# Encoder layer on 8 cores: weights laid out by unit and cast straight into on-chip buffers, a fourth weight buffer, conditioning by rows, gate and tables moved

## The chip, the cores and the metric

One Trainium2 chip. The same program runs on its eight cores, each on its own tokens, without exchange between them. The metric is device microseconds of the slowest core. On each core TensorE multiplies into eight PSUM banks, VectorE, ScalarE and GpSimd do the rest, and SP, ScalarE and GpSimd each issue transfers from a queue of their own, in program order.

## What is computed

One layer on ten sequences of 8192 tokens (10,240 tokens a core, in 20 blocks of 512). `c` is a conditioning vector per sequence. The reference, cut:

```python
ada = silu(c) @ w_ada + b_ada                  # 3 x 1024 columns
shift, scale, gate = split(ada, 3)
h = rms_norm(x, g_pre) * (1 + scale) + shift
qa, ka, va, za, qb, kb, vb, zb, ga, gb = split(h @ w_in)      # 5376 columns
oa = neighbourhood_attention(qa, ka, va, rpb) * silu(za)      # 8 heads, 8 x 16 grid window
ob = sliding_window_attention(qb, kb, vb, sink) * silu(zb)    # 8 heads on 2 kv heads, |t-s| <= 128
merged = sigmoid(ga) * (oa @ w_pa) + sigmoid(gb) * (ob @ w_pb)
out = x + gate * rms_norm(merged @ w_out, g_post)
```

## The kernel before

The weights come as float32 and are used as bf16. They form 17 units, loaded in whole: QA, KA, QB, KVB, VA, ZA, ZB, eight H units (128 columns each of ga, gb and the two projections) and OUT0, OUT1. Each is cast once by GpSimd transfers from `w_in`, `w_pa`, `w_pb`, `w_out` into the DRAM tensor `win_bf`, which has rows of 512 columns, 1 KB each (line 1015). SP loads a unit from there into one of the `NW = 3` buffers `wbuf` (line 1105) whenever the unit three places earlier has been used up. 17 loads make a block.

A function `work_order` writes one list of work items by hand-made rules, and all engines walk through the same list, each doing its share of an item. Items are norms of a tile (`NS` on ScalarE and GpSimd, `NC` on ScalarE), loads of x tiles (`X`, from ScalarE's queue), transposes with modulation (`T`), products by the kind of their weights (`KA`, `VA`, `KB`, `VB`, `QA`, `QB`, `Z`, `G`, `P`, `Y`), score steps (`qk`), value steps (`pv`), and the building of the bias and mask tables (`tables`). Products go through four PSUM banks `MM` in turn; ScalarE or VectorE frees a bank by copying it out. `h` transposed stands in `hT`, three groups of 512 tokens.

The start runs so. SP loads small inputs, the constants `cst` (1.28 MB), then `w_ada` in twelve chunks of 1 MB through three places that lie in `hT` (line 1123). GpSimd issues the casts of KA, VA, KVB and QA at once. ScalarE and GpSimd norm the four x tiles of group 0. TensorE makes shift and scale with `w_ada` as the stationary operand, 8 columns at a time (line 602), copied by VectorE (line 919), then the gate with 512 columns (line 611). The transposes of group 0 follow (line 513), ScalarE modulates into `hT` (line 716), keys (line 487), values (line 480) and the shared keys and values; then group 1 the same way, QA of block 0 (line 497), and the tables: `tables` takes exponentials on ScalarE (lines 676, 679) and multiplies on VectorE (lines 879 to 894). After group 1's norms GpSimd issues all other casts, 51 transfers, in one go. Block k then does its scores (lines 543, 550) and values (lines 578, 589), with products of other blocks between them; the H and OUT products of block k-1 belong to block k, so block 0 has none. VectorE weighs the exponentials with the tables (lines 814 to 826).

Of the kernel before, what the change touches and what calls it, by code (L numbers as in the profile page):

```python
# [12 lines left out]
D_IN = 5376  # L13
# [5 lines left out]
NW = 3  # L19
# [5 lines left out]
N_CST = 2496  # L25
# [57 lines left out]
def work_order(n_tb):  # L83
    order = []
    order += norm_items(0) + four("T", 0) + norm_items(1) + four("KA", 0) + four("VA", 0) + [("KB", 0), ("VB", 0)]
    order += four("T", 1) + four("KA", 1) + four("VA", 1) + [("KB", 1), ("VB", 1)] + four("QA", 0)
    order.append(("tables",))
    order += [("X", 2, 0), ("X", 2, 1)]
    lagging = []
# [22 lines left out]
    for k in range(n_tb):  # L112
# [3 lines left out]
        hs = h_items(k - 1) if k > 0 else []  # L116
# [76 lines left out]
FILLS = ("T", "KA", "KB", "VB", "VA", "QA", "QB", "Z", "G", "P", "Y", "turn")  # L193
# [97 lines left out]
def build(n_tb):  # L291
# [18 lines left out]
    w_in = din("w_in", [D, D_IN])  # L310
    w_pa = din("w_pa", [512, D])
    w_pb = din("w_pb", [512, D])
    w_out = din("w_out", [D, D])
    sink = din("sink", [128, 8])
    rpbx = din("rpbx", [128, 4, 1024])
    cst = din("cst", [128, N_CST])
    ind = din("ind", [128, 2])
    y = nc.dram_tensor("y", [n_own * 128, D], F32, kind="ExternalOutput").ap()
    win_bf = nc.dram_tensor("win_bf", [len(UNITS), 128, 8, 512], BF16).ap()
    ggd = nc.dram_tensor("ggd", [8, D], F32).ap()  # L320
    win_r = w_in.rearrange("(kc p) c -> p kc c", p=128)
# [14 lines left out]
    wbuf = sb("wbuf", [128, NW, 8, 512], BF16)  # L336
# [28 lines left out]
    idb = sb("idb", [128, 128], BF16)  # L365

# [46 lines left out]
    def x_index(j, t):  # L413
        return 4 * j + t
# [19 lines left out]
    def emptied(item):  # L434
# [832 lines left out]
```

## Time and profile before

| | us |
|---|---|
| median of 3 runs | 2780.53 |
| lowest, highest | 2770.33, 2781.55 |
| the profiled execution | 2780.29 |
| its span on the slowest core (core 6) | 2778.4 |
| spans of the eight cores | 2735.8 to 2778.4 |
| first product of conditioning, first score of block 0, of block 1 | 40.3, 197.4, 315.1 |

The span runs from the first to the last instruction of a core. Starts in the rows are counted from its beginning. A piece of TensorE's list that reads "x8" is eight matmuls in a row; in brackets stands how long the engine was idle ahead of it, and what ended that. A float32 matmul appears as two records.

### The profile page before, as it was taken

Reading aid. Unit: us, or ns where it says so; the run is one execution under the profiler, and the core shown is the slowest. Engines: PE = TensorE matmul, PEld = TensorE weight load, DVE = VectorE, ACT = ScalarE, POOL = GpSimd, SP = SyncE. Lnnn points to the kernel's source line nnn. Section 1 sums busy time; section 2 is a strip of 40 time slices with the busy share of each in tenths; the row PEclk is TensorE's granted clock in tenths of the full one; section 3 lists DMA queues with packets and bytes.
Section 4 is the critical chain, followed back from the end, with each engine's and each line's share of the span. In section 5 each row is a group of like instructions: output and inputs, shape, how many; then the busy total and the mean of one; then the engine's idle time right before and its main releaser. Section 6 shows DMA issues by size and latency. Waiting matters only on the chain.

```text
span 2778.4 us, 58072 instructions; the slowest of 8 cores (2735.8 to 2778.4 us)
## 1 busy us (share of the span) xinstructions
PE 2571.7 (93%) x18924; PEld 1403.3 (51%) x19240; DVE 1461.0 (53%) x2803; ACT 1346.6 (48%) x2188; POOL 470.1 (17%) x703
## 2 busy tenths in 40 slices
PE   3866999999999999999999999999999999999997
PEld 3633455555455564555554555645555545546443
DVE  0025445556664555566554565645556565555673
ACT  1144454554554555555555554545555554555442
POOL 1041011121211111121212111111212121111122
PEclk9976899999999999999999999999999999999999
DMA  9699546463645555463645545464636454554554
GB/s 179 197 136 156 141 153 186 147 194 135 206 156 188 168 161 185 154 204 134 219 154 193 170 167 180 148 194 146 197 133 213 150 188 154 174 183 141 171 159 148
DMA packets 300174, 469.72 MB, mean 169 GB/s; under 512 B 44120, under 2 KB 244824, under 8 KB 279280
## 3 DMA queue, kind: packets, MB, share of 16 engines
q1 hardware_dynamic: 223024, 322.84, 36.0%
q0 software_dynamic: 64768, 99.10, 15.2%
q10 hardware_dynamic: 12096, 44.05, 4.6%
q8 instruction: 169, 2.77, 0.4%
q14 instruction: 117, 0.96, 0.1%
HBM read 439.18 MB, written 57.18 MB: 179 GB/s over the span
## 4 chain that ended last, share of the span: by engine, by line
PE 74%; DMA 11%; issue 6%; ACT 3%; DVE 3%; POOL 3%; SPq 1%; ACTq 0%; DVEq 0%; POOLq 0%
PE MM L497 26%; PE MM L502 12%; PE MM L652 10%; PE MM L480 9%; DMA y<-xr 6%; PE MM L487 4%; PE S L543 3%; PE OB L578 3%; DMA wbuf<-win_bf 3%; DMA hT<-w_ada 2%; PE S L550 2%; ACT PT L765 2%; PE OB L602 1%; PE MM L513 1%; POOL win_bf L1015 1%
## 5 line engine op out<-in xcount | busy, mean ns | idle before, releaser
L497 PE MATMUL MM<-hT,wbuf 128*128 128x512 bf16 x3446 | 843.2, 386 | 37.0 <-DMA wbuf<-win_bf 18.9
L765 ACT ACTIVATE PT<-S 128x1024 bf16<-128x1024 f32 (+1 forms) x560 | 539.4, 963 | 281.3 <-PE S L550 161.4
L497 PEld LDWEIGHTS MM<-hT,wbuf 128*128 128x128 bf16 x3584 | 327.6, 99 | 407.0 <-issue 100.2
L743 ACT ACTIVATE th<-MM 128x512 f32<-128x512 f32 x480 | 289.1, 602 | 470.0 <-PE MM L497 329.7
L502 PE MATMUL MM<-hT,wbuf 128*128 128x256 bf16 x3072 | 373.1, 275 | 16.8 <-DMA wbuf<-win_bf 10.6
L502 PEld LDWEIGHTS MM<-hT,wbuf 128*128 128x128 bf16 x3072 | 291.0, 99 | 72.0 <-issue 34.5
L1073 POOL TENSOR_TENSOR mT<-m 128x512 bf16<-128x512 f32 x160 | 203.6, 1272 | 649.4 <-DVE m L968 590.6
L480 PE MATMUL MM<-wbuf,mT 128*128 128x512 bf16 x1222 | 295.7, 379 | 7.5 <-POOL mT L1073 2.6
L652 PE MATMUL MM<-oT,wbuf 128*128 128x512 bf16 x1203 | 295.4, 379 | 6.3 <-issue 3.0
L802 DVE TENSOR_TENSOR PT<-PT,TS 128x1024 bf16<-128x1024 bf16 x230 | 166.0, 722 | 246.1 <-ACT PT L765 245.8
L968 DVE SCALAR_TENSOR_TENSOR m<-th,MM 128x512 f32<-128x512 f32 x320 | 214.4, 684 | 107.2 <-PE MM L652 104.9
L826 DVE TENSOR_TENSOR PT<-PT,TN 128x768 bf16<-128x768 bf16 (+1 forms) x160 | 111.3, 696 | 250.4 <-ACT PT L765 250.1
L487 PE MATMUL MM<-hT,wbuf 128*128 128x512 bf16 x819 | 199.1, 388 | 11.1 <-ACT hT L716 9.9
L480 PEld LDWEIGHTS MM<-wbuf,mT 128*128 128x128 bf16 x1280 | 114.5, 98 | 135.6 <-issue 20.4
L753 ACT ACTIVATE ysq<-MM 128x512 bf16<-128x512 f32 x160 | 95.5, 597 | 168.6 <-PE MM L480 163.9
L652 PEld LDWEIGHTS MM<-oT,wbuf 128*128 128x128 bf16 x1280 | 112.0, 98 | 125.9 <-issue 17.3
L716 ACT ACTIVATE hT<-MM,mod 128x512 bf16<-128x512 bf16 (+1 forms) x200 | 128.5, 743 | 83.5 <-PE MM L513 83.5
L480 PE MATMUL MM<-wbuf,hT 128*128 128x512 bf16 x650 | 157.4, 391 | 12.2 <-ACT KA L730 10.7
L578 PEld LDWEIGHTS OB<-VA,PT 128*128 128x128 bf16 x2560 | 123.7, 99 | 83.6 <-issue 32.1
L578 PE MATMUL OB<-VA,PT 128*128 128x65 bf16 x2560 | 136.0, 195 | 25.1 <-DVE oabS L845 12.2
L959 DVE SCALAR_TENSOR_TENSOR sz<-th,MM 128x512 bf16<-128x512 f32 x160 | 109.6, 685 | 80.1 <-ACT th L743 79.0
L822 DVE SCALAR_TENSOR_TENSOR PT<-PT,small,TN 128x768 bf16<-128x768 bf16 (+1 forms) x80 | 96.1, 1201 | 103.1 <-ACT PT L765 102.9
(86 smaller groups left out, 2518.7 us busy)
## 6 DMA issues: line engine op xcount, KB each, us to landing
wbuf<-win_bf SPq DMA_DIRECT2D x160, 1024.0 KB, 5.4
wbuf<-win_bf SPq DMA_DIRECT2D x160, 768.0 KB, 6.3
xs<-xe ACTq DMA_DIRECT2D x84, 512.0 KB, 5.1
xr<-xe POOLq DMA_DIRECT2D x80, 512.0 KB, 5.1
y<-xr POOLq DMA_DIRECT2D x80, 512.0 KB, 5.9
hT<-w_ada SPq DMA_DIRECT2D x12, 1024.0 KB, 7.1
wbuf<-win_bf SPq DMA_DIRECT2D x20, 512.0 KB, 4.4
win_bf<-w_in POOLq DMA_DIRECT2D x5, 1024.0 KB, 34.2
```

Of the source, the lines that this page charges most:

```text
L480: m = e.matmul(bank[:, :], lhsT=lhs(kc), rhs=wbuf[:, ws, kc, :], start=(kc == 0), stop=(kc == 7))
L487: m = e.matmul(bank[:, :], lhsT=wbuf[:, ws, kc, c0:c0 + 128], rhs=hT[:, kc, o:o + 512], start=(kc == 0), stop=(kc == 7))
L497: m = e.matmul(bank[:, :], lhsT=wbuf[:, ws, kc, c0:c0 + 128], rhs=hT[:, kc, o:o + 512], start=(kc == 0), stop=(kc == 7))
L502: m = e.matmul(bank[:, a:a + 256], lhsT=wbuf[:, ws, kc, c0:c0 + 128], rhs=block_tokens(k, kc, a, a + 256), start=(kc == 0), stop=(kc == 7))
L578: m = e.matmul(OB[u % 2][:, j * 65:(j + 1) * 65], lhsT=pt[:, (j % 2) * 2 + j // 2, q:q + 128], rhs=VA[:, (k + g) % 2, b, 4 * x + j, :], st ...
L652: m = e.matmul(bank[:, :], lhsT=wbuf[:, ws, pi * 4 + c, 256:384], rhs=oT[:, k % 2, pi * 4 + c, :], start=(c == 0), stop=(c == 3))
L716: e.activation(out=hT[:, kc, o + a:o + b], in_=bank[:, kc2 * 512 + a:kc2 * 512 + b], func=AF.Identity, scale=mod[:, 0, kc, s:s + 1], bias= ...
L743: e.activation(out=th[:, i % 2, :], in_=bank[:, :], func=AF.Tanh, scale=0.5).then_inc(s_th, 1)
L765: e.activation(out=pt, in_=sc, func=AF.Exp).then_inc(s_exp, 1)
L802: e.tensor_tensor(out=pt, in0=pt, in1=TS[:, y, :], op=ALU.mult).then_inc(s_p, 1)
L968: e.scalar_tensor_tensor(out=m12[:, pi, :], in0=th[:, i % 2, :], scalar=1.0, in1=bank[:, :], op0=ALU.add, op1=ALU.mult).then_inc(s_m, 1)
L1073: e.tensor_tensor(out=mT[:, fc, :], in0=m12[:, 0, :], in1=m12[:, 1, :], op=ALU.add).then_inc(s_mT, 1)
```

## The change

It has eight parts.

1. The host hands each unit as one array `w_<unit>` of 128 rows in the order in which it is used, so that a row of a unit of 512 columns has 16 KB. The bf16 copies are one DRAM tensor a unit, rows of 8 KB (6 KB for H, 4 KB for KVB).
2. The seven units KA, VA, KVB, QA, QB, ZA, ZB are cast straight into `wbuf` (`load_direct`, GpSimd), used from there, and stored by SP to DRAM for later blocks. H and OUT units are still cast from DRAM to DRAM, ten transfers in place of 34.
3. KA is cast at the start; VA, KVB and QA once five of eight `w_ada` chunks are used; QB, ZA, ZB when the unit four places earlier is used up, and H and OUT behind ZB.
4. `NW` is 4.
5. Conditioning takes `w_ada` in eight chunks of 128 rows by 2048 columns, as the moving operand with silu(c) as the stationary one: 32 matmuls of 512 columns into four banks at once, copied as rows and turned by 16 small matmuls (8 rows by 128 columns).
6. The gate's 1024 columns are loaded behind QA's store (eight transfers of 0.5 MB) and become two items `gate` in block 0, each eight float32 matmuls of 512 columns.
7. Both groups are normed first; the transposes of group 0 stand behind chunk 3 of conditioning. Then `T`, `KA` of group 0, of group 1, values of both, shared keys and values of both.
8. The tables are cut in seven parts that stand between the products of values; their inputs (constants, 0.8 MB, and `rpbx`, 2 MB) are loaded behind the stores of KA, VA and KVB. On VectorE and ScalarE part i of 0 to 3 is one quarter of the grid table, 4 to 6 one third of the window table.

```diff
-NW = 3
+DIRECT = ("KA", "VA", "KVB", "QA", "QB", "ZA", "ZB")
+NW = 4
...
-    order += norm_items(0) + four("T", 0) + norm_items(1) + four("KA", 0) + four("VA", 0) + [("KB", 0), ("VB", 0)]
-    order += four("T", 1) + four("KA", 1) + four("VA", 1) + [("KB", 1), ("VB", 1)] + four("QA", 0)
-    order.append(("tables",))
+    order += norm_items(0) + norm_items(1) + four("T", 0) + four("KA", 0) + four("T", 1) + four("KA", 1)
     order += [("X", 2, 0), ("X", 2, 1)]
+    va = four("VA", 0) + four("VA", 1)
+    for i in range(7):
+        order += va[i:i + 1] + [("tables", i)]
+    order += va[7:] + [("KB", 0), ("VB", 0), ("KB", 1), ("VB", 1)] + four("QA", 0)
...
-        hs = h_items(k - 1) if k > 0 else []
+        hs = h_items(k - 1) if k > 0 else [("gate", 0, 0), ("gate", 0, 1)]
...
+        for kc in range(8):
+            e.wait_ge(d_wst[kc % 3], 16 * (kc // 3 + 1))
+            for c in range(4):
+                m = e.matmul(ada_bank[c], lhsT=siluT[:, kc, :], rhs=wst[:, kc % 3, c * 512:(c + 1) * 512],
+                             start=(kc == 0), stop=(kc == 7))
+                if kc == 7 or c == 3:
+                    m.then_inc(s_adamm, 1)
+            if kc == 3:
+                e.wait_ge(s_idb, 1)
+                for q in range(4):
+                    transposes(("T", 0, q))
...
+        def load_direct(j):
+            nm = units[j][0]
+            if j >= NW:
+                e.wait_ge(s_fill, C.unit_end[units[j - NW]])
+                e.wait_ge(d_cv[units[j - NW][0]], 16)
+            e.dma_start(out=wbuf[:, j % NW, 0:8 * U_W[nm]], in_=w_unit[nm]).then_inc(d_wc[nm], 16)
...
+            if item == ("T", 0, 0):
+                e.wait_ge(s_adamm, 5)
+                for j in range(1, NW):
+                    load_direct(j)
...
+            if C.fill.get(item) in after:
+                j = after[C.fill[item]]
+                load_direct(j)
+                if j == n_direct - 1:
+                    for nm in UNITS:
+                        if nm not in DIRECT:
+                            e.dma_start(out=w_bf[nm], in_=w_unit[nm]).then_inc(d_cv[nm], 16)
...
+        for j in range(3):
             load_unit(j)
+        e.dma_start(out=cb[:, 0:N_CB], in_=cst[:, N_CA:N_CA + N_CB]).then_inc(d_rp, 16)
         for o in range(4):
             e.dma_start(out=rp[o], in_=rpbx[:, o, :]).then_inc(d_rp, 16)
+        load_unit(3)
+        for kc in range(8):
+            e.dma_start(out=gst[kc], in_=wada_r[:, kc, 2048:3072]).then_inc(d_gst, 16)
```

On TensorE the end of conditioning before: the last 8-column products, the gate's (line 611) and the transposes of group 0 (line 513).

```order
L602 MATMUL OB<-TN,hT 128x8 [waits ada]
L602 MATMUL OB<-TN,hT 128x8 x7
L611 MATMUL OB<-hT,TN 8x512 [waits ada,d_wst2]
L611 MATMUL OB<-hT,TN 8x512 x3
L611 MATMUL OB<-hT,TN 8x512 [waits d_wst0]
L611 MATMUL OB<-hT,TN 8x512 x3
L611 MATMUL OB<-hT,TN 8x512 [waits d_wst1]
L611 MATMUL OB<-hT,TN 8x512 x3
L611 MATMUL OB<-hT,TN 8x512 [waits d_wst2]
L611 MATMUL OB<-hT,TN 8x512 x3
L513 MATMUL MM<-idb,xn 128x128 [waits idb,xn]
L513 MATMUL MM<-idb,xn 128x128 x7
```

The same engine now, from chunk 2 to chunk 4 of conditioning (line 612; four matmuls each), with the transposes (line 528) between:

```order
L612 MATMUL S<-hT,siluT 8x512 [waits d_wst0]
L612 MATMUL S<-hT,siluT 8x512
L612 MATMUL OB<-hT,siluT 8x512 x2
L528 MATMUL MM<-idb,xn 128x128 [waits idb,xn]
L528 MATMUL MM<-idb,xn 128x128 x7
L528 MATMUL MM<-idb,xn 128x128 [waits xn]
L528 MATMUL MM<-idb,xn 128x128 x7
L528 MATMUL MM<-idb,xn 128x128 [waits xn]
L528 MATMUL MM<-idb,xn 128x128 x7
L528 MATMUL MM<-idb,xn 128x128 [waits xn]
L528 MATMUL MM<-idb,xn 128x128 x7
L612 MATMUL S<-hT,siluT 8x512 [waits d_wst1]
```

The gate's products are gone from here, and the transposes have moved ahead of the last four chunks. Behind the chunks stand 16 matmuls of line 622, then the keys of group 0.

On GpSimd before, from the last norm of group 1 on: the first of the 51 late casts.

```order
L1058 TENSOR_SCALAR small<-small 128x1 [waits ssq]
L1061 TENSOR_TENSOR small<-small 128x1 [waits ms]
L1015 DMA win_bf<-w_in 1024x1x512
L1015 DMA win_bf<-w_in 1024x1x64 x8
L1015 DMA win_bf<-w_in 1024x1x512
L1015 DMA win_bf<-w_in 1024x1x128 x2
L1015 DMA win_bf<-w_pa 128x4x128
L1015 DMA win_bf<-w_pb 128x4x128
```

And now: the last norm of group 1, the three casts that wait for conditioning (`adamm`), three that wait for a used-up unit (`fill`), the H and OUT casts, and the first norm of group 2.

```order
L1067 TENSOR_SCALAR small<-small 128x1 [waits ssq]
L1070 TENSOR_TENSOR small<-small 128x1 [waits ms]
L1042 DMA wbuf<-w_VA 128x4096 [waits adamm]
L1042 DMA wbuf<-w_KVB 128x2048
L1042 DMA wbuf<-w_QA 128x4096
L1042 DMA wbuf<-w_QB 128x4096 [waits fill,d_cv_KA]
L1042 DMA wbuf<-w_ZA 128x4096 [waits fill,d_cv_VA]
L1042 DMA wbuf<-w_ZB 128x4096 [waits fill,d_cv_KVB]
L1103 DMA bf_H<-w_H 32x12288 x8
L1103 DMA bf_OUT<-w_OUT 32x16384 x2
L1067 TENSOR_SCALAR small<-small 128x1 [waits ssq]
```

The casts stand on one engine with the norms. In both lists the eight norm steps of groups 0 and 1 are ahead of them.

On VectorE before, from the values of group 0 to the first products of the tables (line 879):

```order
L951 CAST VA<-MM 128x8x64 [waits fill,memset] x4
L944 CAST VB<-MM 128x8x64 [waits fill,memset]
L951 CAST VA<-MM 128x8x64 [waits fill] x4
L944 CAST VB<-MM 128x8x64 [waits fill]
L879 TENSOR_TENSOR TN<-oT,xr 128x4x192 [waits texp]
L879 TENSOR_TENSOR TN<-oT,xr 128x4x256
L879 TENSOR_TENSOR TN<-oT,xr 128x4x192
L879 TENSOR_TENSOR TN<-oT,xr 128x4x192 [waits texp]
```

And now, from the first values on (values line 964; tables lines 901, 907):

```order
L964 CAST VA<-MM 128x8x64 [waits fill,memset]
L901 TENSOR_TENSOR TN<-oT,sz 128x4x192 [waits texp]
L907 TENSOR_TENSOR DN<-oT,sz 64x4x96
L901 TENSOR_TENSOR TN<-oT,sz 128x4x256
L907 TENSOR_TENSOR DN<-oT,sz 64x4x128
L901 TENSOR_TENSOR TN<-oT,sz 128x4x192
L907 TENSOR_TENSOR DN<-oT,sz 64x4x96
L964 CAST VA<-MM 128x8x64 [waits fill,memset]
L901 TENSOR_TENSOR TN<-oT,sz 128x4x192 [waits texp]
L907 TENSOR_TENSOR DN<-oT,sz 64x4x96
```

The six steps of a quarter of the table now stand between one value copy and the next, so the copies that free TensorE's banks wait behind them.

## Rows read from the trace of the kernel before

**Rows 1.** The page: span, and TensorE's busy time with its share

```profile
span 2778.4 us, 58072 instructions; the slowest of 8 cores (2735.8 to 2778.4 us)
...
PE 2571.7 (93%) x18924; PEld 1403.3 (51%) x19240; DVE 1461.0 (53%) x2803; ACT 1346.6 (48%) x2188; POOL 470.1 (17%) x703
```

**Rows 2.** Windows: busy us per engine, PEclk granted clock, DMA share, GB/s

```profile
200.00:240.00 40.00, 14.21 (x72) 5.43 (x75) 27.26 (x43) 16.73 (x41) 14.03 (x20) 0.61 1.18 160
280.00:300.00 20.00, 18.07 (x118) 7.85 (x118) 10.80 (x24) 9.73 (x14) 0.00 (x0) 0.81 0.91 173
300.00:400.00 100.00, 97.36 (x682) 46.74 (x694) 47.77 (x97) 51.31 (x73) 13.07 (x16) 0.92 0.44 144
```

**Rows 3.** TensorE in order of time: start, us, line, operation, idle before

```profile
40.31 6.97 PE L602 MATMUL OB<-TN,hT 128*128 128x8 f32 x32 [40.31 <-DMA hT<-w_ada]
...
62.26 41.10 PE L602 MATMUL OB<-TN,hT 128*128 128x8 f32 x192 [5.17 <-DMA hT<-w_ada]
...
117.13 3.59 PE L611 MATMUL OB<-hT,TN 128*8 128x512 f32 x8 [0.87 <-DMA hT<-w_ada]
...
127.57 8.85 PE L487 MATMUL MM<-hT,wbuf 128*128 128x512 bf16 x31 [4.96 <-ACT hT L716]
...
197.36 0.37 PE L543 MATMUL S<-QA,KA 64*128 64x192 bf16 x4 [1.16 <-ACT QA L724]
...
220.97 0.59 PE L578 MATMUL OB<-VA,PT 128*128 128x65 bf16 x8 [10.28 <-DVE PT L822]
...
235.41 0.61 PE L543 MATMUL S<-QA,KA 64*128 64x256 bf16 x4 [8.00 <-ACT PT L765]
...
315.12 0.50 PE L543 MATMUL S<-QA,KA 64*128 64x192 bf16 x4
```

**Rows 4.** The same of VectorE, from 177 to 220 us

```profile
177.22 0.69 DVE L951 CAST VA<-MM 128x512 bf16<-128x512 f32 x1 [16.23 <-PE MM L480]
...
198.00 5.83 DVE L879 TENSOR_TENSOR TN<-oT,xr 128x768 bf16<-128x768 f32 x6 [9.59 <-ACT oT L676]
...
219.81 1.02 DVE L822 SCALAR_TENSOR_TENSOR PT<-PT,small,TN 128x768 bf16<-128x768 bf16 x1 [0.19 <-DVE TS L894]
```

**Rows 5.** The same of ScalarE, from 32 to 233 us

```profile
32.80 1.06 ACT L698 ACTIVATE xn<-xs 128x1024 bf16<-128x1024 f32 x1 [6.61 <-DMA xs<-xe]
...
39.07 1.15 ACT L704 ACTIVATE xn<-xs,small 128x1024 bf16<-128x1024 f32 x1 [1.14 <-POOL small L1061]
...
232.72 1.15 ACT L704 ACTIVATE xn<-xs,small 128x1024 bf16<-128x1024 f32 x1 [17.26 <-POOL small L1061]
```

**Rows 6.** The same of GpSimd: one of its issue pieces, with the idle ahead

```profile
200.80 1.72 POOL L1015 DMA_DIRECT2D win_bf<-w_in  x2 [13.61 <-issue]
```

**Rows 7.** DMA queues: packets, MB, share; 0 to 150, then 150 to 300

```profile
q1 hardware_dynamic: 13392, 18.73, 42.4%
q0 software_dynamic: 4342, 3.86, 22.5%
...
q0 software_dynamic: 37656, 12.34, 87.9%
```

**Rows 8.** DMA queues from 40 to 50 us

```profile
q0 software_dynamic: 1093, 0.66, 58.7%
q1 hardware_dynamic: 1089, 1.10, 46.2%
```

**Rows 9.** DMA issues and us to landing, 50 to 60, then 80 to 100

```profile
hT<-w_ada SPq DMA_DIRECT2D x1, 1024.0 KB, 12.0
...
hT<-w_ada SPq DMA_DIRECT2D x3, 1024.0 KB, 5.8
```

**Rows 10.** TensorE's waits behind 260 us (total, times, longest), and one

```profile
PE MM L497 <- DMA wbuf<-win_bf: 18.9, 12, 2.4
...
PE MM L502 <- DMA wbuf<-win_bf: 10.6, 6, 2.5
...
448.22 2.18 PE L502 MATMUL MM<-hT,wbuf 128*128 128x256 bf16 x13 [2.51 <-DMA wbuf<-win_bf]
```

More of the change, by code:

```diff
@@ L403, in build, with weights @@
     s_ssy, s_sy, s_ry, s_t1, s_xo = (sem(n) for n in ("ssy", "sy", "ry", "t1", "xo"))
-    N_CONST = 16 * 8
-    N_TAB = 12 + 12 + 3
+    N_CONST = 16 * 6
+    tab_end = [6, 12, 18, 24, 25, 26, 27]
+    units = sorted(C.unit, key=C.unit.get)
+    direct = [j for j, (nm, k) in enumerate(units) if nm in DIRECT and nm not in [u[0] for u in units[:j]]]
+    n_direct = len(direct)
+    assert direct == list(range(n_direct))
+    def weights(ws, nm):
+        return wbuf[:, ws, 0:8 * U_W[nm]].rearrange("p (a b) -> p a b", a=8)
     def col(c, b=0):
@@ L452, in emptied @@
             return s_th, C.th[item] + 1
+        if what == "gate":
+            return s_ggrow, item[2] + 1
         if what == "P":
@@ L473, in unit_of_work, with rows, key_features @@
             j = C.unit[unit_of(item)]
-            e.wait_ge(d_wb[j % NW], 16 * (j // NW + 1))
-            return j % NW
-        def rows(item, lhs, ws):
+            if j < n_direct:
+                e.wait_ge(d_wc[units[j][0]], 16)
+            else:
+                e.wait_ge(d_wb[j % NW], 16 * sum(i % NW == j % NW for i in range(n_direct, j + 1)))
+            return weights(j % NW, units[j][0])
+        def rows(item, lhs, w):
             bank = bank_of(item)
             for kc in range(8):
-                m = e.matmul(bank[:, :], lhsT=lhs(kc), rhs=wbuf[:, ws, kc, :], start=(kc == 0), stop=(kc == 7))
+                m = e.matmul(bank[:, :], lhsT=lhs(kc), rhs=w[:, kc, :], start=(kc == 0), stop=(kc == 7))
             m.then_inc(s_fill, 1)
-        def key_features(item, ws, c0):
+        def key_features(item, w, c0):
             bank = bank_of(item)
@@ L617, in pe_prog @@
             if what == "T":
-                transposes(item)
+                if k > 0:
+                    transposes(item)
+            elif what == "gate":
+                if item[2] == 0:
+                    e.wait_ge(d_gst, 16 * 8)
+                bank = bank_of(item)
+                for kc in range(8):
+                    m = e.matmul(bank[0:8, :], lhsT=siluT[:, kc, :], rhs=gst[kc][:, item[2] * 512:(item[2] + 1) * 512],
+                                 start=(kc == 0), stop=(kc == 7))
+                m.then_inc(s_fill, 1)
             elif what == "KA":
@@ L696, in act_prog @@
                 n = x_index(k, t)
+                if k == 1 and t == 0:
+                    e.wait_ge(s_fill, C.fill["T", 0, 3] + 1)
                 e.wait_ge(d_x[n % 2], 16 * (n // 2 + 1))
@@ L1041, in load_xr @@
                 e.dma_start(out=xr[:, i % NXR, :], in_=xe[(i + 2) * 128:(i + 3) * 128, :]).then_inc(d_xr[i % NXR], 16)
[L1043 to L1046 removed]
+        load_direct(0)
+        after = {C.unit_end[units[j - NW]] - 1: j for j in range(NW, n_direct)}
         e.memset(small[:, SM_MH:SM_MH + 1], -0.5).then_inc(s_memset, 1)
@@ L1132, in sp_prog @@
+        e.wait_ge(s_tab, tab_end[3])
+        e.dma_start(out=gp8[:, 0, :], in_=b_gate8).then_inc(d_gp8, 16)
+        e.dma_start(out=gp8[:, 1, :], in_=g_post8).then_inc(d_gp8, 16)
+        for j in range(4, len(units)):
             nm, k = units[j]
@@ L1216, in prep_inputs @@
     }
+    for nm in UNITS:
+        common["w_" + nm] = np.ascontiguousarray(chunks(unit[nm]).reshape(128, -1))
     in_maps = []
```

302 lines of the change are left out of this document (131 added, 171 removed).

## The prediction

> **What bounds the kernel now.** I read the page first [rows 1]. TensorE is busy 93% of the span, so only its idle or half-speed time can be won. The stretches by window [rows 2] show where that is: from 300 us on TensorE is busy 97.4 of each 100 us, and before that it is not, with the granted clock at 0.61 to 0.81. The listing of TensorE in order of time [rows 3] divides the first 315 us: nothing until 40.3, conditioning (w_ada) until 120.7, keys and values until the first score matmul of block 0 at 197.4, block 0 until the first of block 1 at 315.1. Four things set the end there. The first w_ada chunk lands at 40. Then the 8-column float32 matmuls of line 602 take 214 ns each, 41.1 us in a row, while w_ada chunks land within 5.8 us of their issue [rows 3, 9], so TensorE and not the transfer is the bound. After 197 the tables are made on VectorE (198.0 to 219.8), in front of the first weighting [rows 4]. And GpSimd stands in its late cast issues (the longest gap between two is 13.6 us), so that ScalarE waits 17.3 us for its next rstd, until 232.7 [rows 5, 6]. The last view is the waits of TensorE behind 300 us [rows 10]: 18.9 + 10.6 = 29.5 us over 18 places for a weight transfer, each like the one at 448.2: the query unit of group B, asked for only when the first output unit has left one of three buffers.
>
> **The change, part by part.** The sum is made against the profiled execution, 2780.3 us with a span of 2778.4; the median of the three runs is 2780.5, so nothing is corrected between them.
>
> *To the first chunk.* Before chunk 0 there now are one cast (KA) instead of four, six small loads instead of eight, 0.46 MB of constants instead of 1.28. What transfers cost: in the first 150 us queue q0 (casts) took 22.5% of 150 = 33.8 us for 3.86 MB written, 8.7 us/MB; q1 took 42.4% = 63.6 us for 18.73 MB, 3.4 us/MB [rows 7]. KA 1.05 MB is 9.2 us; constants, two x tiles and chunk 0, 2.56 MB, are 8.7; some 2 us for the small ones and 2 to start: TensorE begins at 22 instead of 40. A chunk that finds the other queues empty could land some 4 us sooner.
>
> *Conditioning.* 128 small float32 matmuls (two records each) become 32 with 512 columns, which the trace shows on line 611: 8 records in 3.59 us, so 0.9 us each and 3.6 a chunk [rows 3], at a granted clock of 1.00. A chunk needs 3.6 us of transfer as well, so neither leads by much. Behind chunk 3 the transposes of group 0 are put in; they need the fourth x tile, normed at 40.2 before, of which 6.6 us were a wait for x beside the casts [rows 5]. I take 38.5. Then 4 x 3.6 = 14.4: conditioning is summed at 53. Added are 16 transposing matmuls of two records at 214 ns, 6.8 us, and some 2 us of small VectorE steps: modulation at 62. From there hT and the keys cost what they do now, from 120.7 to 136.4 = 15.7 us less the 2 us of transposes that are already made, then 15.7 for group 1 [rows 3]: 62 + 14 + 15.7 = 92. The 16 gate matmuls and their four chunks leave this place. If the clock is at its 1.2 GHz level here, a chunk is 7.2 us and the stage up to 29 us longer; against that stands 1.00 in these rows from the first matmul.
>
> *Casts and tables.* GpSimd waits for five chunks (about 42) but its queue first holds all eight norm steps. Those of group 1 start when the transposes free xn (38.5) and take two tiles in 7.4 us [rows 5], with a wait for the third x tile some 18 in all: the casts are issued at about 57, not at 42. VA lands at 57 + 1 + 9.2 + 2 = 69, KVB at 74, QA at 83. SP is in order too: the table inputs (2.9 MB) stand behind the stores of VA and KVB, so they start at 74 and with the stores (1.6 MB) and the rest of QA's cast land between 86 and 98; I take 94. TensorE is at its first VA product at 92, so both arrive together and the tables start at 95. VectorE has the tables, 198.0 to 219.8 = 21.8 us [rows 4], with the eight copies of VA banks between them, each shorter than one table step (six of these take 5.83 us), 5.6 in all: 95 + 21.8 + 5.6 = 122.4. TensorE can only run four banks ahead; behind it come VB of group 1 (2.2) and four QA products (8.9, as for the keys) and 1.2 of copy [rows 3]: **block 0 starts at 135 instead of 197.4, 62 us earlier**. What the casts of 16 KB rows cost is shown nowhere; bounds are 6.8 us/MB (two bytes read for one written at q1's rate) and 10.7 (131.9 us for 12.34 MB of the late ones [rows 7]), which moves the start by -4 to +8. I take 8.7, the row nearest in row size.
>
> *Block 0.* Before it lasts 315.1 - 197.4 = 117.7. From 200 to 240 us TensorE was busy 14.2 us and idle 25.8 [rows 2], the two great gaps being 10.3 us for the first weighting, which stood behind the tables, and 8.0 for exponentials behind GpSimd's issues [rows 3]. The tables are gone from here. GpSimd's standing goes too if ten casts of whole rows don't fill its queue, as 51 casts of short rows did (list of GpSimd above). Together -25. Added are 16 gate matmuls, 0.9 us at clock 1.00 and 1.1 at the 0.81 of this stretch [rows 2]: +17.7, less some idle that they fill, +15. Without the gaps the clock should not be at 0.61 but at 0.81 [rows 2]: -4. **Block 0: 14 us shorter**. The H and OUT casts (8.4 MB, 73 us; bounds 57 and 90) run beside it and beside 5 MB of reloads; they are used first some 20 us into block 1, about 110 us after their issue, which hides them.
>
> *All later blocks.* With four buffers the query unit is asked for when the values' unit ends, eight products earlier, and the waits of 29.5 us have no cause left. Some of that time will come back as a wait for an engine behind it, so **25**. Rows of 8 KB instead of 1 KB make transfers no more than a little faster and nobody waits for them.
>
> Sum: 62 + 14 + 25 = 101, **2780.3 - 101 = 2679 us**. Ends: the start from -47 to -70, block 0 from 0 to -22, the later blocks from -15 to -29.5; not all at one end together: 2660 to 2710 for this case alone.
>
> **Two rules of the skill.** While casts and w_ada ran together, 40 to 50 us, q0 moved 1093 packets and q1 1089 [rows 8], and the chunk asked for in the next 10 us landed after 12.0 us, where alone it took 5.8 [rows 9]. The Trainium skill, DMA: Bandwidth & Descriptors, section Queues, rings and completion order, says that each DMA engine goes round its queues packet by packet; the trace agrees (1093 to 1089). By that rule longer w_ada rows take more beside a cast of short rows, but a cast with rows of 16 KB may take its share back. The same page, Issuing engines are not separate DMA queues, says that DMAs from any engine interleave on the same 16, which speaks against early casts: it is the first rival.
>
> **Rivals.** *One: the early casts hold up w_ada, or the table inputs come late.* If GpSimd reached its casts at 42, chunks 5 to 7 would land 12 us apart instead of 6 [rows 9], +15 to 18 on conditioning; or if the casts are as slow as the late ones the table inputs land at 105 to 110, +12. For it: 12.0 against 5.8. Against: the norm steps stand in front on GpSimd. Time 2692 to 2705, say 2697. *Two: the H and OUT casts still hold block 0*, by GpSimd's queue or by large packets in front of the x tiles, for which ScalarE waits in order. Price: the gap of 8.0 us and half of what is idle around it, some 11, and 0 to 25 of waits for x: 2690 to 2715, say 2700. *Three: slower than before.* The weights' 8 KB rows, 17 transfers a block, keep the x and y transfers out in every block, and ScalarE stands at the norm. From 101/19 = 5.3 us a block it decides. Against it: behind 300 us the DMA engines are busy 44% of the time [rows 2]. At 7 us a block, 2810. *Four: the edit does less than it says*: the wait for the query unit turns into one for the banks of its copies: 25 becomes 5, 2699.
>
> **Chances.** Forecast 0.62; rival one 0.14; two 0.09; four 0.10; three 0.02; a start or block 0 better than all my ends 0.03. The range that holds 8 in 10 goes from 2655 to 2718. A measurement here can't tell less than 0.5% (14 us) from no change; within it or above lie only sums of several rivals and the third: faster 0.95, same 0.02, slower 0.03.
>
> **What would show it.** Right: TensorE's first matmul at 20 to 24; 3.6 us a chunk; the casts of VA, KVB and QA at 55 to 60; the first table step at 92 to 100; the first score matmul at 130 to 140, that of block 1 near 238; no wait for a weight transfer behind it. Wrong: 7 us a chunk (clock), table inputs landing behind 105 (rival one), GpSimd idle between H casts or ScalarE waiting for x (two), block lengths over those of before (three), query products that wait for ScalarE (four).

## The result, and the profile after

| | changed kernel | kernel before |
|---|---|---|
| median of 4 runs each | 2745.9 us | 2781.0 us |
| lowest to highest | 2733.7 to 2750.4 | 2770.3 to 2787.4 |
| profiled execution; its span; mean span of its 8 cores | 2750.4; 2748.3; 2717 | 2780.3; 2778.4; 2756 |

The ratio is 0.9869 with a 95% interval of 0.9838 to 0.9900: 1.3% faster. The forecast was 2679 us with a range of 2655 to 2718, so the time lies 67 us above the forecast and 28 us outside the range. In some executions the cores of one die, or of both, show a lower granted clock and take longer; all medians, ratios and trace readings here leave them out. The page after, as [rows 1]:

```profile
span 2748.3 us, 58039 instructions; the slowest of 8 cores (2691.4 to 2748.3 us)
...
PE 2573.4 (94%) x19080; PEld 1356.0 (49%) x19080; DVE 1459.8 (53%) x2791; ACT 1346.4 (49%) x2188; POOL 438.6 (16%) x672
```

The beginning, TensorE of core 5 in order of time, answers to [rows 3]:

```profile
21.62 3.57 PE L612 MATMUL S<-hT,siluT 128*8 128x512 f32 x4 [21.62 <-DMA hT<-w_ada]
...
39.13 1.96 PE L528 MATMUL MM<-idb,xn 128*128 128x128 bf16 x32
...
57.26 3.85 PE L622 MATMUL OB<-oabN,TN 8*128 8x8 f32 x32 [0.93 <-DVE TN L939]
...
69.23 9.57 PE L502 MATMUL MM<-hT,wbuf 128*128 128x512 bf16 x32 [8.12 <-ACT hT L738]
...
138.71 0.34 PE L558 MATMUL S<-QA,KA 64*128 64x192 bf16 x4 [1.10 <-ACT QA L746]
...
181.31 0.50 PE L558 MATMUL S<-QA,KA 64*128 64x192 bf16 x4 [13.21 <-ACT PT L785]
...
207.28 0.61 PE L558 MATMUL S<-QA,KA 64*128 64x256 bf16 x4 [13.24 <-ACT PT L785]
...
258.01 0.34 PE L558 MATMUL S<-QA,KA 64*128 64x192 bf16 x4
```

Block 0 starts at 138.7 instead of 197.4 and block 1 at 258.0 instead of 315.1. So 58.7 us are won in front of block 0, and block 0 is no shorter: 119.3 us here, 117.7 before. Behind the start of block 1 the slowest core takes 2748.3 - 258.0 = 2490.3 us where it took 2778.4 - 315.1 = 2463.3: **27 us of the gain are given back there**. As a mean over the eight cores (blocks begin with the first group-A score matmul after a group-B one) the account is:

| stretch, mean of 8 cores | before | after | difference | predicted |
|---|---|---|---|---|
| start of block 0 | 196.9 | 136.7 | -60.2 | -62 |
| block 0 | 110.1 | 119.8 | +9.7 | -14 |
| block 1 | 123.6 | 122.6 | -1.0 | -25 for it and all behind it |
| blocks 2 to 18, one block | 125.93 | 126.74 | 17 x 0.82 = +13.9 | |
| the rest (block 19 and the end) | 185.0 | 183.3 | -1.6 | |

The sum is -39 and is the difference of the two mean spans. Why block 0 is long stands in ScalarE's and GpSimd's rows and in the queues of core 5, first ScalarE in block 0:

```profile
178.83 1.06 ACT L721 ACTIVATE xn<-xs 128x1024 bf16<-128x1024 f32 x1 [20.23 <-DMA xs<-xe]
...
205.08 1.06 ACT L721 ACTIVATE xn<-xs 128x1024 bf16<-128x1024 f32 x1 [11.94 <-DMA xs<-xe]
```

GpSimd's casts (the first row is one of the early ones), each with the time that its issue took:

```profile
62.17 0.62 POOL L1042 DMA_DIRECT2D wbuf<-w_VA  x1
...
131.84 3.96 POOL L1103 DMA_DIRECT2D bf_H<-w_H  x8
135.78 0.98 POOL L1103 DMA_DIRECT2D bf_OUT<-w_OUT  x2
```

Queues and issues from 140 to 180 us (packets, MB, share of the engines; then KB and us to landing):

```profile
q0 software_dynamic: 250, 3.75, 86.2%
q1 hardware_dynamic: 244, 1.84, 11.3%
q10 hardware_dynamic: 154, 0.57, 4.5%
...
xs<-xe ACTq DMA_DIRECT2D x2, 512.0 KB, 41.9
wbuf<-bf_KA SPq DMA_DIRECT2D x1, 1024.0 KB, 88.5
```

GpSimd puts ten casts out in 5 us and stands nowhere, as hoped. But then the cast queue q0 and SyncE's q1 move the same number of packets, 250 and 244 (ScalarE's q10 154), and a cast's is 15 KB against 7.5 and 3.7. It also takes longer than its length alone would make it: 86.2% of 16 engines for 40 us over 250 packets is 2.2 us for one, against 0.30 us for one of q1. So the casts have 86% of the engines. An x tile takes 42 us (median of the two asked for here), ScalarE waits for it in order, and TensorE stands twice for 13 us behind exponentials that ScalarE has not got to. The windows of the same core, against [rows 2]:

```profile
140.00:180.00 40.00, 25.80 (x165) 9.52 (x162) 13.18 (x29) 14.92 (x23) 1.53 (x4) 0.92 1.02 155
180.00:220.00 40.00, 22.88 (x134) 9.36 (x135) 13.87 (x29) 16.16 (x22) 2.63 (x6) 0.70 1.01 151
...
300.00:400.00 100.00, 95.73 (x758) 53.12 (x755) 52.15 (x101) 48.85 (x81) 15.86 (x25) 0.99 0.52 171
```

DMA share 1.02 and 1.01 with TensorE busy 25.8 and 22.9 of 40 us: block 0 is bound by its transfers. Behind it, TensorE's waits from 440 to 2700 us:

```profile
PE MM L512 <- ACT QB L749: 39.5, 11, 7.3
PE MM L517 <- ACT QB L749: 15.1, 4, 6.3
```

Here `QB L749` is ScalarE's copy of a product of the queries of group B out of its bank. No wait for a weight unit is left (29.5 us in [rows 10]); in the same place TensorE now waits 54.6 us for ScalarE's copies of the queries of group B. One such place, first GpSimd, then ScalarE and TensorE:

```profile
508.03 0.54 POOL L1092 DMA_DIRECT2D y<-xr  x1
...
515.14 0.61 POOL L1048 DMA_DIRECT2D xr<-xe  x1 [5.52 <-DMA y<-xr]
515.75 0.55 POOL L1092 DMA_DIRECT2D y<-xr  x1
...
526.95 0.60 POOL L1048 DMA_DIRECT2D xr<-xe  x1 [9.60 <-DMA y<-xr]
527.55 0.54 POOL L1092 DMA_DIRECT2D y<-xr  x1
528.17 0.19 POOL L1067 TENSOR_SCALAR small<-small 128x1 f32<-128x1 f32 x1
```

```profile
517.68 0.60 ACT L749 ACTIVATE QB<-MM 128x512 bf16<-128x512 f32 x1
...
529.17 1.15 ACT L727 ACTIVATE xn<-xs,small 128x1024 bf16<-128x1024 f32 x1 [8.00 <-POOL small L1070]
530.22 0.58 ACT L749 ACTIVATE QB<-MM 128x512 bf16<-128x512 f32 x1
```

```profile
530.94 2.85 PE L512 MATMUL MM<-hT,wbuf 128*128 128x512 bf16 x8 [4.41 <-ACT QB L749]
```

To be read as a chain (rstd is the norm's factor for each row, which GpSimd makes and ScalarE multiplies by): GpSimd may ask for the next residual tile (line 1048) only when the y store of the tile that last used the buffer has landed. Two of these requests stand in its program between the last y stores of a block and the first norm step of the next. The store issued at 515.75 holds GpSimd until 526.95; rstd comes at 528.5, ScalarE's scaling at 529.2, the third query copy behind it, and the product that needs a bank at 530.9. The kernel before has the same order. There ScalarE waited for rstd 71 us in blocks 2 to 18 (mean of the cores), but TensorE lost only 10.4 us by it, and 21.4 us to the weight unit at the same place.

### The profile page after: what moved, and what is told of

The parts are those of the page before. It is cut to its first block, busy times and chain, and to the rows that moved or that the text cites. A ratio compares the mean times of both kernels' runs of the same rounds, so it can differ in the third digit from the quotient of the medians.

```text
span 2748.3 us, 58039 instructions; the slowest of 8 cores (2691.4 to 2748.3 us)
## 1 busy us (share of the span) xinstructions
PE 2573.4 (94%) x19080; PEld 1356.0 (49%) x19080; DVE 1459.8 (53%) x2791; ACT 1346.4 (49%) x2188; POOL 438.6 (16%) x672
## 4 chain that ended last, share of the span: by engine, by line
PE 72%; DMA 16%; issue 4%; POOL 2%; ACT 2%; DVE 2%; another core or an unknown queue 1%; SPq 0%; ACTq 0%; POOLq 0%; DVEq 0%
PE MM L512 25%; DMA y<-xr 12%; PE MM L517 11%; PE MM L671 10%; PE MM L495 8%; PE MM L502 5%; PE S L558 3%; PE OB L593 3%; PE S L565 2%; DMA xs<-xe 2%; PE OB L604 1%; PE MM L528 1%; PE MM L538 1%; POOL xr L1048 1%; DVE xr L1000 1%
## 5 line engine op out<-in xcount | busy, mean ns | idle before, releaser
L512 PE MATMUL MM<-hT,wbuf 128*128 128x512 bf16 x3584 | 864.0, 385 | 41.8 <-ACT QB L749 39.5
L671 PE MATMUL MM<-oT,wbuf 128*128 128x512 bf16 x1280 | 309.9, 380 | 0.0
L495 PE MATMUL MM<-wbuf,mT 128*128 128x512 bf16 x1280 | 302.1, 380 | 2.6 <-POOL mT L1076 2.6
L502 PE MATMUL MM<-hT,wbuf 128*128 128x512 bf16 x840 | 203.3, 387 | 18.1 <-ACT hT L738 12.7
L671 PEld LDWEIGHTS MM<-oT,wbuf 128*128 128x128 bf16 x1280 | 112.0, 98 | 125.9 <-issue 17.3
L727 ACT ACTIVATE xn<-xs,small 128x1024 bf16<-128x1024 f32 x84 | 96.5, 1149 | 131.9 <-POOL small L1070 131.9
L558 PE MATMUL S<-QA,KA 64*128 64x192 bf16 (+1 forms) x1280 | 119.4, 266 | 29.2 <-ACT PT L785 28.1
```

The costliest lines, as they stand in the source:

```text
L495: m = e.matmul(bank[:, :], lhsT=lhs(kc), rhs=w[:, kc, :], start=(kc == 0), stop=(kc == 7))
L502: m = e.matmul(bank[:, :], lhsT=w[:, kc, c0:c0 + 128], rhs=hT[:, kc, o:o + 512], start=(kc == 0), stop=(kc == 7))
L512: m = e.matmul(bank[:, :], lhsT=w[:, kc, c0:c0 + 128], rhs=hT[:, kc, o:o + 512], start=(kc == 0), stop=(kc == 7))
L558: m = e.matmul(S[:, c:c + 64 * (hi - lo)], lhsT=KA[hf * 64:(hf + 1) * 64, (k + g) % 2, 2 * x + hp, b * 128:(b + 1) * 128], rhs=QA[hf * 64: ...
L671: m = e.matmul(bank[:, :], lhsT=w[:, pi * 4 + c, 256:384], rhs=oT[:, k % 2, pi * 4 + c, :], start=(c == 0), stop=(c == 3))
```

## The experiments

Each is an edit of the changed kernel unless it says otherwise, and all compute the full result. The ratio is to the kernel before, timed beside it. The kernels were timed in several sessions, so small differences between medians are read from the traces. "Block" is the mean of blocks 2 to 18 over the eight cores of the profiled execution; "waits" are TensorE's in a stretch of 2130 us from block 2 on, mean of the eight cores.

| kernel | median us | ratio (95%) | block 0 | block 1 | block | waits: query copies, weight unit |
|---|---|---|---|---|---|---|
| before | 2781 | 1 | 110.1 | 123.6 | 125.93 | 10.4, 21.4 |
| changed | 2746 | 0.987 (0.984 to 0.990) | 119.8 | 122.6 | 126.74 | 41.9, 0 |
| e1_again | 2743 | 0.989 (0.985 to 0.992) | 120.9 | 122.6 | 127.07 | 29.4, 20.9 |
| e2_defer | 2665 | 0.957 (0.948 to 0.965) | 121.9 | 122.6 | 122.98 | 0, 0 |
| e3_spread | 2735 | 0.984 (0.974 to 0.994) | 96.8 | 137.9 | 127.37 | |
| e4_short | 2754 | 0.989 (0.978 to 0.9995) | 135.2 | 122.6 | 127.02 | |
| e5_before_defer | 2733 | 0.985 (0.983 to 0.987) | 107.7 | 122.6 | 124.22 | 0, 17.6 |
| e6_defer_three | 2691 | 0.969 (0.967 to 0.972) | 121.1 | 122.6 | 124.38 | 0, 19.1 |
| e7_defer_spread | 2648 | 0.954 (0.952 to 0.956) | 89.6 | 136.3 | 123.21 | |
| e8_h_short | 2710 | 0.974 (0.970 to 0.979) | 120.4 | 122.6 | 124.89 | 19.1, 0 |
| e9_defer_early | 2672 | 0.960 (0.956 to 0.964) | 120.7 | 122.6 | 122.98 | |
| e10_defer_spread2 | 2632 | 0.945 (0.941 to 0.949) | 89.5 | 122.7 | 123.21 | 0, 0 |

**e2_defer: is it GpSimd's order?**

```diff
             elif what == "res":
-                load_xr(i + 2)
+                if item[2] < 2:
+                    load_xr(i + 2)
 ...
             elif what == "P" and item[3] == 1:
 ...
+                if fc == 1 and k > 0:
+                    load_xr(4 * k)
+                    load_xr(4 * k + 1)
```

> The changed kernel, but GpSimd no longer asks for the first two residual tiles of the next block between the last y stores of a block; it asks for them some 25 us later, behind the second sum of the gated halves. No wait for a y store is then in front of GpSimd's rstd. Theory (this in-order queue is what makes the query copies late): the waits for query copies fall from 37 and 59 us to under 10, blocks go from 126.0 and 128.6 to about 123.5, time 2746 - 40 to 50 = about 2700 (2690 to 2712). Rival (ScalarE is late for another reason, its own load or the x transfers): under 8 us of change, 2738 to 2750.

Measured 2665 us, 81 us below the changed kernel, and better than the theory's 2690 to 2712. GpSimd at the same place, core 5:

```profile
500.96 0.62 POOL L1096 DMA_DIRECT2D y<-xr  x1 [2.24 <-DVE xr L1000]
...
505.39 0.60 POOL L1096 DMA_DIRECT2D y<-xr  x1 [2.66 <-DVE xr L1000]
507.24 0.18 POOL L1067 TENSOR_SCALAR small<-small 128x1 f32<-128x1 f32 x1 [1.25 <-ACT xn L721]
```

The norm step follows 1.9 us behind the last y store instead of having to sit a landing out. Every block from block 1 on is now 122.6 to 124.0 us on all eight cores, where those from block 2 on had been 122.8 to 132.6 and different on each. That is also why the time fell by more than the 64 us of the means (17 x 3.76): the slowest core, which is the metric, had been 31 us above the mean in the profiled execution (22 in the kernel before) and is now some 9 above.

**e1_three and e1_again: does the fourth buffer itself cost?**

```diff
-            e.wait_ge(s_fill, C.unit_end[units[j - NW]])
+            back = NW if j < 22 else 3
+            e.wait_ge(s_fill, C.unit_end[units[j - back]])
```

> The changed kernel, but from unit 22 on (block 1) SyncE asks for a weight unit only when the third unit before it is done, as before the change; the four buffers stay. Theory (the fourth buffer's earlier loads land on top of the y stores, GpSimd stands longer behind them, and ScalarE's norm and the query copies come late): TensorE's waits for the query copies fall from 37 (core 0) and 59 us (core 5) to under 25, 25 to 30 us of waits for a weight transfer come back, and since the loss by the fourth buffer was larger than its gain, core 5's blocks go from 128.6 to about 126.5: 2715 to 2735. Rival (the query copies wait for ScalarE whatever the loads do): weight waits come back on top, 2745 to 2775.

Only two of its times can be compared: 2738 lies between the two ranges and 2753 in the rival's, which decides nothing. The same kernel again:

> The kernel of e1_three again, whose profiled run was disturbed; its two undisturbed runs were 2738 and 2753. After e2_defer the theory is: the waits for the query copies are there whether three or four units are asked for ahead; with four they cover the wait for the unit. So now weight waits of 15 to 25 us come back, the waits for query copies fall from 37 and 59 us to 10 to 30, the sum of both stays between 30 and 50 us, blocks 2 to 18 take 125.9 as before the change or up to 126.7, 2735 to 2750. Rival (the earlier loads themselves delay the y stores): the sum of both falls below 30 us and blocks to 125.5 or less.

Measured 2743; core 5 from 440 us on:

```profile
PE MM L512 <- DMA wbuf<-bf_QB: 16.5, 11, 2.8
PE MM L512 <- ACT QB L749: 16.4, 9, 4.0
PE MM L517 <- ACT QB L749: 12.1, 5, 4.1
PE MM L517 <- DMA wbuf<-bf_QB: 8.0, 5, 2.4
```

The weight waits are back and the waits for copies only shrink, to a sum of 50 us, against 42 in the changed kernel. So my first theory, that the earlier loads of the fourth buffer are what made the blocks longer, fell; but so did the new expectation that the blocks come back to 125.9 to 126.7: they stayed at 127.1. Something else than the timing of the loads had made the place worse since before the change.

**e5_before_defer and e6_defer_three: each half alone.** The order of e2_defer in the kernel before; and e2_defer with the three-place wait of e1.

> The kernel before, with three buffers and short rows, and only the order on GpSimd changed as in e2_defer: the first two residual tiles of the next block are asked for behind the second sum of the gated halves. Theory (the in-order stand behind the y stores costs in the kernel before too, partly hidden by the wait for the query unit): waits for a weight transfer stay or grow to 20 to 35 us, waits for query copies go, blocks from 125.9 to about 124.2, 2781 - 30 = about 2750 (2742 to 2762). Rival (with three buffers the weight wait bounds the same place, so nothing is won): blocks 125.5 or more, 2772 to 2784.

> e2_defer, but from unit 22 on SyncE asks for a weight unit only when the third unit before it is done. It prices the fourth buffer where nothing hides it. Theory: the waits of 29.5 us for the query unit, on which the prediction's 25 us rested, come back nearly whole, blocks from 123.0 to 124.3 or more, 2666 + 20 to 30 = 2686 to 2696. Rival (the fourth buffer is worth nothing): 2660 to 2672.

e6_defer_three came as its theory had it. In e5_before_defer the blocks did (124.22 against "about 124.2"), but the time fell further than the 2742 to 2762 expected, and the weight waits shrank a little instead of staying or growing. The order alone is worth 44 us in the kernel before (2733 against 2777 beside it), with 17.6 us of weight waits still there and none for copies. With the order mended the fourth buffer is worth 2691 - 2665 = 26 us by the medians and 17 x 1.40 = 24 by the blocks, which is the 25 that the prediction had counted on; with the old order it was worth nothing that can be measured (2743 against 2746).

**e8_h_short: what made the blocks longer?** The H units get back their old packets, by gaps between the eight pieces in the buffer.

```diff
     def weights(ws, nm):
+        if nm[0] == "H":
+            return wbuf[:, ws, :].rearrange("p (a b) -> p a b", a=8)[:, :, 0:384]
 ...
+            out = weights(j % NW, nm) if nm[0] == "H" else wbuf[:, j % NW, 0:8 * U_W[nm]]
-            e.dma_start(out=wbuf[:, j % NW, 0:8 * U_W[nm]], in_=w_bf[nm]).then_inc(d_wb[j % NW], 16)
+            e.dma_start(out=out, in_=w_bf[nm]).then_inc(d_wb[j % NW], 16)
```

> The changed kernel, but the H units lie in their buffers with gaps, eight pieces of 384 columns a partition, so that their loads go in packets of 768 bytes as before the change and not of 6 KB. e1_again left open why blocks 2 to 18 take 0.8 us more than before the change (126.7 against 125.9) although three-place timing gave nothing back (127.1). Theory (the long rows of the weights stand in front of the y stores, for which GpSimd waits): blocks back to 125.7 to 126.2, ScalarE's waits for rstd down by a fifth, 2746 - 14 = about 2732. Rival (the difference is not from row lengths): blocks 126.4 to 127.2, 2738 to 2752.

Measured 2710 and 124.9 a block, a larger gain than the theory's (2732, 125.7 to 126.2). Core 5 from 440 us on:

```profile
PE MM L514 <- ACT QB L751: 16.3, 10, 3.3
PE MM L519 <- ACT QB L751: 6.4, 5, 2.6
```

An H load itself became slower (6.6 us against 5.2 to landing, medians of 128), and the kernel faster by 36 us: ScalarE's wait for rstd fell from 105 to 82 us. The long rows of H cost 1.85 us in every block while GpSimd's chain stood, since three H units are asked for while the y stores land. The traces have the stores too: the third y store of a block, for which the second request waits, lands after 9.4 us in the changed kernel, 8.1 here and 8.3 in the kernel before (means of blocks 2 to 18 on eight cores). So the length of H's rows alone makes the stores late. Why, no run shows; that the stores' 4 KB packets get a smaller share of the engines beside packets of 6 KB is the reading that fits. With the chain gone the long rows cost little: 124.38 in e6_defer_three against 124.22 with the short rows of e5_before_defer, two kernels that differ in more than the rows. The longer rows of KVB were not tried for themselves.

**e3_spread and e4_short: what holds block 0?** One cast every four products; and all ten at once, in short pieces.

```diff
-                if j == n_direct - 1:
-                    for nm in UNITS:
-                        if nm not in DIRECT:
-                            e.dma_start(out=w_bf[nm], in_=w_unit[nm]).then_inc(d_cv[nm], 16)
 ...
+        late = {33 + 4 * i: nm for i, nm in enumerate([u for u in UNITS if u not in DIRECT])}
 ...
+            if C.fill.get(item) in late:
+                nm = late[C.fill[item]]
+                e.wait_ge(s_fill, C.fill[item] + 1)
+                e.dma_start(out=w_bf[nm], in_=w_unit[nm]).then_inc(d_cv[nm], 16)
```

```diff
-                            e.dma_start(out=w_bf[nm], in_=w_unit[nm]).then_inc(d_cv[nm], 16)
+                            e.dma_start(out=w_bf[nm].rearrange("p (a b) -> a p b", a=8),
+                                        in_=w_unit[nm].rearrange("p (a b) -> a p b", a=8)).then_inc(d_cv[nm], 16)
```

> The changed kernel, but the ten H and OUT casts are issued one every four products (H0 in the middle of block 0's first products, the outputs in block 1) instead of all ten at the end of the first third of block 0. Theory (ten casts queued at once starve the x tiles): the x tiles land within 12 us instead of 25, ScalarE's waits of 20.2 and 11.9 us and TensorE's of 13.2 and 13.2 shrink to under 5 each, block 0 takes about 98 to 104 instead of 119 us: 2721 to 2731. Rival (the casts cost what their bytes cost, whenever they are issued): the stalls spread, block 0 115 or more, 2742 to 2750.

> The changed kernel, but the ten H and OUT casts are written as eight pieces of 384 or 512 columns a partition, so their packets are of 768 to 1024 bytes out and not of 6 to 8 KB; same bytes, same moment of issue, and the later loads are unchanged. Theory (the size of the casts' packets starves the x tiles, as each queue gets its turn by packets): x tiles land in about 12 us, block 0 takes 105 to 110 us, 2731 to 2738. Rival (what counts is the volume and the number of casts in the queue, not the packets): x lands after 20 to 25 us as now, block 0 117 to 121, 2742 to 2750. A third outcome: GpSimd's queue fills with the many descriptors and its norm stands, 2750 or more.

Spread, block 0 took 96.8 us, a little less than the theory's 98 to 104, although the two x tiles asked for beside the first casts still took 26 and 23 us and not under 12. But block 1 took 137.9, which the theory had not said; two waits for weights of core 5 show where:

```profile
246.83 3.57 PE L512 MATMUL MM<-hT,wbuf 128*128 128x512 bf16 x8 [5.27 <-DMA wbuf<-bf_QB]
...
263.02 3.37 PE L512 MATMUL MM<-hT,wbuf 128*128 128x512 bf16 x8 [4.93 <-DMA wbuf<-bf_ZA]
```

In short pieces the third outcome came. GpSimd stands 29.2 and 12.8 us in cast issues, as it did in the kernel before [rows 6]. That its queue was full is the reading that fits; shown is that the same ten casts at the same place make it stand only when they are cut into short pieces:

```profile
162.14 1.07 POOL L1103 DMA_DIRECT2D bf_H<-w_H  x1 [29.20 <-issue]
...
177.83 1.06 POOL L1103 DMA_DIRECT2D bf_OUT<-w_OUT  x1 [12.75 <-issue]
```

```profile
179.94 1.15 ACT L727 ACTIVATE xn<-xs,small 128x1024 bf16<-128x1024 f32 x1 [41.70 <-POOL small L1070]
...
195.63 1.06 ACT L721 ACTIVATE xn<-xs 128x1024 bf16<-128x1024 f32 x1 [0.30 <-DMA xs<-xe]
```

ScalarE now waits for GpSimd's rstd and no longer for x. The transfers beside the casts are quick again, which bears the packet theory out: the two x tiles asked for at 181 and 191 us, with casts still outstanding, land after 14 and 16 us, where those at 154 and 182 us of the changed kernel took 51 and 53. Yet the casts still have most of the engines' time. A KB of theirs costs the engines about the same at either length, 0.15 us in the long packets and 0.16 here (79.8% of 16 engines for 40 us over 3.22 MB), so their rows change who waits and not what the casts take. Issues and queue from 140 to 180 us, then the two queues from 136 to 152:

```profile
q0 software_dynamic: 8076, 3.22, 79.8%
...
wbuf<-bf_KA SPq DMA_DIRECT2D x1, 1024.0 KB, 16.2
...
q1 hardware_dynamic: 360, 2.60, 60.8%
q0 software_dynamic: 1798, 0.82, 49.4%
```

KA's reload takes 16.2 us beside packets of 0.4 KB (I had expected packets of twice that length) and 88.5 beside those of 15 KB, both counted from the issue and so with the transfers ahead of it in SyncE's queue. Long rows starve the other queues, short ones make GpSimd stand; of what was tried, only fewer casts at a time avoid both. The Trainium skill, DMA: Bandwidth & Descriptors, section Queues, rings and completion order, says that an engine goes round its queues by packets: the 250 to 244 above agree, turn for turn. The 8076 to 432 packets of q0 and q1 here don't, partly because q1 had nothing outstanding from 157.7 us on. But from 136 to 152 us, with a load of q1 outstanding all the time (QA's, asked for at 136.0, landed at 152.6), they are 1798 to 360, so with short cast packets it is not one turn each as the profile counts packets.

**e7_defer_spread and e10_defer_spread2: both mends together.** e2_defer with `late` at every sixth product from the 36th; then with the two OUT casts at the 98th and 106th:

```diff
+        late = {36 + 6 * i: "H%d" % i for i in range(8)}
+        late.update({98: "OUT0", 106: "OUT1"})
```

> e2_defer, and the ten H and OUT casts are issued one every six products from the 36th on (e3_spread had one every four from the 33rd, and gave back in block 1, by reloads that came late, 15 of the 23 us that it won in block 0). Theory (the price in both blocks is the transfers that share the engines with the casts, less of them at a time delays nothing much): block 0 about 100 to 108, block 1 123 to 130, 2648 to 2660. Rival (what is spread is paid where it is spread to): blocks 0 and 1 together 240 or more as in e2_defer (244.5), 2660 to 2672.

> e7_defer_spread, but the two OUT casts are issued at the 98th and 106th product instead of the 84th and 90th. In e7_defer_spread block 1 lost 12 us in one wait for an H unit whose load took over 20 us beside them. Theory: that wait goes, block 1 from 136 to 123 to 128, block 0 stays at 90: 2650 - 8 to 12 = about 2640. Rival (the H casts themselves, or SyncE's order, hold up that unit): block 1 133 or more, 2646 to 2652.

The first gave 2648 and block 0 at 89.6, better than my 100 to 108, with block 1 at 136.3, outside my 123 to 130. Core 2 has a single wait there, beside the OUT casts:

```profile
291.50 3.57 PE L512 MATMUL MM<-hT,wbuf 128*128 128x512 bf16 x8 [11.92 <-DMA wbuf<-bf_H]
```

The second removed it: block 1 122.7, **2632 us, 0.945 of the kernel before (0.941 to 0.949)**, 114 us below the changed kernel and the best of all.

**e9_defer_early: rival one for itself.** In e2_defer the three casts are put ahead of group 1's norm steps.

```diff
-            if item == ("T", 0, 0):
+            if item == ("NS", 1, 0):
                 e.wait_ge(s_adamm, 5)
```

> e2_defer, but GpSimd issues the casts for VA, KVB and QA ahead of the norm of group 1, as soon as five w_ada chunks are used (45 us instead of 62), so that they run beside chunks 5 to 7. It measures the prediction's rival one. Theory of that rival: chunks 5 to 7 land in about 12 us instead of 6 and conditioning ends 10 to 18 us later, but the casts are done 12 to 17 us earlier, so that the start of block 0 is reached with table inputs at 82 to 88 instead of 99: block 0 at 130 to 140, 2660 to 2670. The other: the engines have room beside the chunks, conditioning ends within 4 us of now, tables start at 90 instead of 100, block 0 at 127 to 130, 2656 to 2661.

The casts go out at 44.4 us instead of 62.2, and the last chunk is late:

```profile
58.68 3.57 PE L612 MATMUL S<-hT,siluT 128*8 128x512 f32 x4 [6.08 <-DMA hT<-w_ada]
...
145.37 0.34 PE L558 MATMUL S<-QA,KA 64*128 64x192 bf16 x4 [1.00 <-ACT QA L746]
```

A chunk took 14.6 us to land (7.9 in the changed kernel, 40 to 62 us), conditioning ended 8.5 us later than in the changed kernel, a little less than the 10 to 18 of the rival's theory, and block 0 began at 147.0 (mean) instead of 137.1, worse than either theory's range. The medians, 2672 and 2665, have overlapping intervals; the traces don't. So the early casts do hold up w_ada, and the changed kernel escapes only since its norm steps delay them.

## Why the prediction was wrong

**Right: the start.** First matmul 21.6 (22), transposes 39.1 (38.5), last step of the conditioning 57.3 to 61.1, modulation at 63.4 (62), the VA cast landed at 72 (69), table inputs at 98.7 (94), the first table step at 99.9 (95), the last before 126.5 (122.4), block 0 at 136.7 as a mean and 138.7 on core 5 (135). Of -62, -60.2 came. The casts were issued 5 us later than worked out (62.2 against 57), the late chunks landed behind a DMA share near 1, and 16 transposing matmuls took 3.85 us instead of 6.8. These partly cancelled, by luck.

**Wrong: "the H and OUT casts run beside it ... used first some 20 us into block 1, about 110 us after their issue, which hides them".** That reasoning looked only at who uses the casts. It did not ask who shares the engines with them: x tiles and reloads, for which ScalarE and TensorE wait in order. Rival two named that mechanism and gave it 0.09 at a price of 21 us; its first half, GpSimd's queue, did not come and its second did, with the sign it had named, ScalarE waiting for x. Against -14 stands +9.7: a term mis-sized by 24 us. The rest of the term was right or even timid, for with the casts out of the way block 0 takes 89.5 us with the gate matmuls in it. I had also read the length of block 0 from the slowest core, 117.7, where the mean was 110.1: the forecast is 103.7 from the one and 96.1 from the other.

**Wrong: "the waits of 29.5 us have no cause left ... so 25".** The waits did go; but the sentence takes a wait for the only thing that ends late at its place. Behind it stood ScalarE's copies, late by GpSimd's order; some 70 us of ScalarE's waits for rstd behind 440 us were in the trace of before and I read none of them. The 29.5 us were the slowest core's too; the mean of the cores was 21.4. Rival four had this with 20 us and 0.10, and its sign, query products that wait for ScalarE, came; but it took for granted that no more than the 25 could be lost, and the place cost more than before. What the runs show in place of the -25: nothing for the fourth buffer (17 x (126.74 - 127.07) = -6, within what one execution tells), +19 for what e1_again has beside the kernel before (17 x (127.07 - 125.93)), and -24 to -26 for the same buffer once the order is mended. That the +19 are the rows is argued from e8_h_short, where short rows of H win 17 x 1.85 = 31 us with four buffers; with three they were not tried.

**Wrong: "Rows of 8 KB instead of 1 KB make transfers no more than a little faster and nobody waits for them."** Also in its fact: full-width units were read in 8 KB rows before as well. Only the H rows (768 bytes) and KVB's (512) became longer: on core 5, 160,983 packets under 2 KB from 440 to 2500 us became 7,488. Rival three named the direction and priced it at 7 us a block, with 0.02; e8_h_short prices it at 1.85.

**The chances.** I weighed the rivals one at a time, and three of them came together, each in part. The sum with two and four, 2679 + 21 + 20 = 2720, is already outside my range, and it was excluded as a sum of several rivals. All work through engines that stand in order behind a transfer, and so I should not have taken them as independent.

## What to carry to other kernels

When a wait is removed, look at what ends second at the same place, on every engine in that chain; here it was two requests in GpSimd's queue that waited for stores to land, ahead of a norm step that itself takes under 1 us, and asking some 25 us later was worth 44 us before the change and 81 after. A bulk transfer is hidden only if nothing else that is waited for goes through the engines meanwhile: give it out piece by piece, and check where the pieces end too. Where the blocks are uneven among the cores, the slowest core pays for it: it was 22 us above the mean before, 31 after, 9 in e2_defer.

## What had not been expected of the hardware

Ten casts with long rows took 86.2% of the DMA engines with the same number of packets (250) as a queue that got 11.3% (244), and a 512 KB tile then took 42 us to land. Loading H in 6 KB rows instead of 768-byte ones made the H loads faster (5.2 against 6.6 us) and the kernel 36 us slower. In e10_defer_spread2 block 15 is 3.5 us longer on every core than in e2_defer (126.2 to 127.1 against 122.8 to 123.0), and in e7_defer_spread it is as well (125.5 to 127.1), but not in e9_defer_early: so it goes with the spread casts of blocks 0 and 1. On core 0 of e10_defer_spread2 2 us of it are a wait for VectorE; why only there stays open.
